# Stores, loads and norms reordered around the units of a three-layer kernel, and the scan's decays clamped on ScalarE

### What does this kernel compute?

```python
seg = a_cum[:, :, :, None] - a_cum[:, :, None, :]
decay = jnp.exp(jnp.where(causal, seg, -jnp.inf))
cb = jnp.einsum('bcqgn,bckgn->bcqkg', cm, bm)
y_diag = jnp.einsum('bcqkg,bcqkgh,bckghp->bcqghp', cb, decay, xdt)
```

```python
q_nope, q_rope = q[..., :MLA_NOPE], rope(q[..., MLA_NOPE:], positions)
q_full = jnp.concatenate([q_nope, q_rope], axis=-1)
```

### Which lines change?

- GpSimd: the four stores of the `mem` stage, the loads of x that lie between them and the norm of x stand ahead of the building of the bias (`d_e`, `d_skew`, `bias`), no longer behind it. The squares of x move to later units of block 3.
- The scan's clamp goes from VectorE (16 instructions at unit 13) to ScalarE (8 at unit 14, 8 at unit 15, a Relu of the negated difference); the exponential, of the negated value, goes from unit 14 to unit 3 of the next group. Tanh and the product behind it go one unit back.
- The transposes of a scan group's output go from units 2 and 4 to 3 and 6 (1 and 4 for the last group), the copies behind them to one unit after.
- Memory attention of the even layer starts at unit 6, not 4; the steps of the short convolution go one to three units back.
- Odd layer: the rotated parts of two heads are loaded, rotated and transposed together (the columns of the weight are ordered for it).
- Ends: gains load on ScalarE's queue, positions early; four warm-up matmuls, not six; the last four units are waited for one by one; half the output is stored from ScalarE's queue.

```diff
-AHEAD = 6
+AHEAD = 4
...
+        for b in range(4):
+            store_tile(halves(d_mem), At(b), b % 2, sums_out, B0["mem"] + b + 3)
+            if b < 2:
+                load_tile(x_v, At(b + 2), b, [(squared, b + 5)])
+        norm(1)
         pool.dma_start(pl_row[:, :, :], halves(io["p"])).then_inc(late_in, 16)
-
         pool.wait_ge(e_built, 3)
         pool.dma_start(d_e[:, 0:H3], e_rows[:, :]).then_inc(bias_in, 16)
...
-        for b in range(4):
-            store_tile(halves(d_mem), At(b), b % 2, sums_out, B0["mem"] + b + 3)
-            if b < 2:
-                load_tile(x_v, At(b + 2), b, [(squared, b + 5)])
-        norm(1)
...
-            if (b, k) in ((2, 6), (2, 7), (3, 3), (3, 4)):
-                n = ((2, 6), (2, 7), (3, 3), (3, 4)).index((b, k))
+            if (b, k) in ((3, 0), (3, 1), (3, 5), (3, 6)):
+                n = ((3, 0), (3, 1), (3, 5), (3, 6)).index((b, k))
...
-            pair_of("ein", 2, i, 1, 8, x3_t, 0, lambda p: mem_job(0, At(0, i, 1), p - 4))
+            pair_of("ein", 2, i, 1, 8, x3_t, 0, lambda p: mem_job(0, At(0, i, 1), p - 6))
...
-                if p == 2 + 2 * h:
+                if p == (3 if n < 3 else 1) + 3 * h:
                     pe.wait_ge(s_tile, n + 1)
                     pe.wait_ge(turn_lo, 2 * (TURN["sy"] + n) + h + 2)
...
+        def decays(n, t):
+
+            act.wait_ge(s_ac, n.times(16, 16))
+            for h in range(HG):
+                d_ = dec[:, t, h * P:(h + 1) * P]
+                last = nc.scalar.activation(d_, d_, ACT.Relu, scale=-1.0,
+                                            bias=acum[:, bass.ds(n.times(HG, 32 * t + h), 1)])
+            last.then_inc(s_min, 1)
+
         def open_decays(n):
-            act.wait_ge(s_min, n.times(1, 1))
-            nc.scalar.activation(dec[:, :, :], dec[:, :, :], ACT.Exp).then_inc(s_dec, 1)
+            act.wait_ge(s_min, n.times(2, 2))
+            nc.scalar.activation(dec[:, :, :], dec[:, :, :], ACT.Exp, scale=-1.0).then_inc(s_dec, 1)
...
-            if p == 3:
+            if p == 3 and g:
+                open_decays(n)
+            if p == 4:
                 act.wait_ge(s_conv, n.times(3, 3))
...
-            if p == 14 and not last_group:
-                open_decays(n + 1)
+            if p in (14, 15) and not last_group:
+                decays(n + 1, p - 14)
...
-        def decays(n):
-
-
-            dve.wait_ge(s_ac, n.times(16, 16))
-            for t in range(TH):
-                for h in range(HG):
-                    d_ = dec[:, t, h * P:(h + 1) * P]
-                    last = nc.vector.tensor_scalar(d_, d_, acum[:, bass.ds(n.times(HG, 32 * t + h), 1)],
-                                                   0.0, ALU.subtract, ALU.min)
-            last.then_inc(s_min, 1)
```

More of the change, by code:

```diff
@@ L213, in program @@
     ybuf, = row_of(WD, ("ybuf", [P, TH, D], F32))
-    (kr, cosn, sinn, ang, ang2, ang3, lz0, lz1, lp0, lp1, lpt0, lpt1, kr_t) = row_of(
+    (kr, cosn, sinn, ang, ang2, ang3, lz0, lz1, lp0, lp1, lpt0, lpt1) = row_of(
         WD + 73 * K, ("kr", [P, TH, 64], F32), ("cosn", [P, TH, 64], F32), ("sinn", [P, TH, 64], F32),
@@ L217, in program @@
         ("lz0", [P, H3], F32), ("lz1", [P, H3], F32), ("lp0", [P, H3], F32), ("lp1", [P, H3], F32),
-        ("lpt0", [P, H3], F32), ("lpt1", [P, H3], F32), ("kr_t", [P, TOK], F32))
+        ("lpt0", [P, H3], F32), ("lpt1", [P, H3], F32))
     lz, lp, lpt = (lz0, lz1), (lp0, lp1), (lpt0, lpt1)
-    kr_pad = place("kr_pad", [P, TH, P], F32, WD + 76 * K)
-    lq0, lq1, lkv0, lkv1, lqk0, lqk1 = row_of(
-        XT + 3 * K, ("lq0", [P, TH, 192], F32), ("lq1", [P, TH, 192], F32),
+    kr_pad = place("kr_pad", [P, TH, 192], F32, WD + 76 * K)
+    kr_t = place("kr_t", [P, 2, TOK], F32, END + 16 * K)
+    lq0, lq1, lrope0, lkv0, lkv1, lqk0, lqk1 = row_of(
+        XT + 3 * K, ("lq0", [P, TH, P], F32), ("lq1", [P, TH, P], F32), ("lrope0", [P, TH, P], F32),
         ("lkv0", [P, TH, 256], F32), ("lkv1", [P, TH, 256], F32),
         ("lqk0", [P, 2 * TOK], F32), ("lqk1", [P, 2 * TOK], F32))
-    lq2 = place("lq2", [P, TH, 192], F32, XT + 14 * K)
+    lq2 = place("lq2", [P, TH, P], F32, XT + 14 * K)
+    lrope = (lrope0, place("lrope1", [P, TH, P], F32, WD + 74 * K + 512))
     lkv2 = place("lkv2", [P, TH, 256], F32, WD + 86 * K)
@@ L229, in program @@
         WD + 60 * K, ("lr0", [P, TOK], F32), ("lr1", [P, TOK], F32),
-        ("lsm", [P, 16], F32), ("rswap", [P, TH, 64], F32))
+        ("lsm", [P, 16], F32), ("rswap", [P, TH, P], F32))
     lr = (lr0, lr1)
@@ L272, in program @@
     x_in = sem("x_in")
+    act_moved = sem("act_moved")
     turned = sem("turned")
@@ L380, in _ @@
         for t in range(TH):
-            for b in (0, 2, 1, 3):
-                s_ = fin_ready if b < 2 else fin_act
-                sp.wait_ge(s_, 2 * t + b % 2 + 1)
+            for b in range(2):
+                sp.wait_ge(fin_ready, 2 * t + b + 1)
                 sp.dma_start(out_v[:, t, b * NBW:(b + 1) * NBW], res[:, b, t, :]).then_inc(fin_out, 16)
-        sp.wait_ge(fin_out, 16 * 8)
+        sp.wait_ge(fin_out, 16 * 4)
+        sp.wait_ge(act_moved, 16 * 5)
     @block.gpsimd
@@ L405, in all_stored @@
                 pool.wait_ge(tile_moved[s], 16 * (count + 1))
-        pool.dma_start(gain[:, 0:122], io["gain_cols"]).then_inc(tile_moved[0], 16)
+        pool.dma_start(posi[:, :], io["positions"]).then_inc(tile_moved[0], 16)
         pool.memset(ident[:, :], 0.0).then_inc(zeroed, 1)
@@ L420, in _ @@
         pool.dma_start(inv[:, :], io["inv"].partition_broadcast(P)).then_inc(small_in, 16)
-        pool.dma_start(posi[:, :], io["positions"]).then_inc(small_in, 16)
         pool.memset(tri[:, :], 1.0).then_inc(mask_ready, 1)
@@ L663, in load_latent @@
                 pool.wait_ge(l_y_ps, J)
-            pool.dma_start(lq[s][:, :, :], q_v[:, :, 192 * J:192 * (J + 1)]).then_inc(at_loaded[s], 16)
+            if J % 2 == 0:
+                j = J // 2
+                if j:
+                    pool.wait_ge(at_loaded[3], AT_LOADS + 16 * j)
+                pool.dma_start(lrope[j % 2][:, :, :], q_v[:, :, 2048 + P * j:2048 + P * (j + 1)])\
+                    .then_inc(at_loaded[3], 16)
+            pool.dma_start(lq[s][:, :, :], q_v[:, :, P * J:P * (J + 1)]).then_inc(at_loaded[s], 16)
             pool.dma_start(lkv[s][:, :, :], kv_v[:, :, 256 * J:256 * (J + 1)]).then_inc(at_loaded[s], 16)
@@ L676, in _ @@
             store_block(kv_v, "ukv", b, 0, At(b), b % 2)
-            if b == 3:
+            if b == 2:
                 for s in range(2):
@@ L717, in last_units @@
         def last_units(u, src, chunk, bank):
-            for n in range(SPLIT_T):
-                pe.wait_ge(lo_ready, u + n + 1 + RING)
             for t in range(TH):
@@ L723, in last_units @@
                 for n in range(SPLIT_T):
+                    if t == 0:
+                        pe.wait_ge(lo_ready, u + n + 1 + RING)
                     for c in range(UCH):
@@ L1036, in short @@
         def short(p, j):
-            if p == 6 + 7 * j:
+            if p == 8 + 7 * j:
                 if j:
@@ L1104, in omem_beside @@
                 pe.wait_ge(r_kr, 1)
-                for t in range(TH):
-                    mm = nc.tensor.transpose(ps_s[:, t * P:(t + 1) * P], kr_pad[:, t, :], ident[:, :])
+                for a in range(2):
+                    at = 64 * (1 - a)
+                    for t in range(TH):
+                        mm = nc.tensor.transpose(ps_s[:, (a * TH + t) * P:(a * TH + t + 1) * P],
+                                                 kr_pad[:, t, at:at + P], ident[:, :])
                 mm.then_inc(pe_once, 1)
@@ L1135, in latent_heads @@
                     pe.wait_ge(at_loaded[J % 3], AT_LOADS + 32 * (J // 3 + 1))
-                    pe.wait_ge(l_rot, J + 1)
+                    if J % 2 == 0:
+                        pe.wait_ge(l_rot, J // 2 + 1)
                     pe.wait_ge(l_pt, J + 1)
@@ L1145, in latent_heads @@
                     mm.then_inc(l_qk_ps, 1)
[L1146 to L1149, removed]
+                    if J % 2 == 0:
+                        for t in range(TH):
+                            mm = nc.tensor.transpose(turn[1][:, t * P:(t + 1) * P], lrope[J // 2 % 2][:, t, :],
+                                                     ident[:, :])
+                        mm.then_inc(l_qr_ps, 1)
                 if q == 1:
                     pe.wait_ge(l_qk, J + 1)
-                    pe.wait_ge(l_qr, J + 1)
+                    pe.wait_ge(l_qr, J // 2 + 1)
                     pe.wait_ge(l_z, J + 1)
-                    q_n, k_n, q_r = lqk[s][:, 0:TOK], lqk[s][:, TOK:2 * TOK], lr[s]
+                    q_n, k_n, q_r = lqk[s][:, 0:TOK], lqk[s][:, TOK:2 * TOK], lr[J // 2 % 2]
                     for out, qw, kw in ((ps_s[:, 0:P], slice(0, P), slice(0, P)),
@@ L1157, in latent_heads @@
                         nc.tensor.matmul(out, q_n[:, qw], k_n[:, kw], start=True, stop=False)
```

(91 more changed lines are left out.)

### What does the profiler show before the change?

One profiled execution on the slowest core, in us unless ns is written; L12 is line 12 of the kernel. 1 busy time (PEld: TensorE's weight loads), 2 busy tenths in 40 slices (PEclk: granted clock), 3 DMA queues, 4 the chain that ended last, 5 costly groups with the idle time before them and its releaser, 6 DMA issues.

```text
span 2757.1 us, 36301 instructions
## 1 busy us (share of the span) xinstructions
PE 2701.6 (98%) x12481; PEld 2245.9 (81%) x12481; DVE 1528.9 (55%) x1866; ACT 1348.6 (49%) x1777; POOL 197.9 (7%) x282
## 2 busy tenths in 40 slices
PE   9799999999999999999999999999999999999998
PEld 7588888888888888888888887887777889888886
DVE  6344455566555555554444654446777755546754
ACT  6344455654444444444444554445455445555543
POOL 2100011100000000000000001101100000121100
PEclk9899999999999999999999999999999999999999
DMA  8766666666655555556666766666666666675564
GB/s 304 244 213 218 220 217 216 202 221 229 225 198 183 195 189 187 190 187 206 206 206 206 246 212 207 219 199 238 202 203 221 236 208 218 220 268 200 174 212 151
DMA packets 161506, 585.48 MB, mean 212 GB/s; under 512 B 18944, under 2 KB 18992, under 8 KB 160640
## 3 DMA queue, kind: packets, MB, share of 16 engines
q1 hardware_dynamic: 134208, 486.07, 53.4%
q0 software_dynamic: 27200, 98.05, 10.7%
HBM read 542.06 MB, written 43.56 MB: 212 GB/s over the span
## 4 chain that ended last, share of the span: by engine, by line
PE 90%; DVE 3%; DMA 3%; ACT 2%; issue 1%; POOL 0%; ACTq 0%; POOLq 0%; DVEq 0%; SPq 0%
PE acc L711 28%; PE acc L713 28%; PE acc L712 28%; DVE cv L2096 1%; PE turn L744 1%; DVE w_lo L1698 1%; ACT w_hi L1214 1%; DMA raw<-stream 1%; PE turn L1010 1%; DVE dec L2071 0%; DMA d_skew<-d_e 0%; DMA m_qkv<-d_mem 0%; PE ps_s L1157 0%; PE ps_s L1158 0%; ACT cv L1503 0%
## 5 line engine op out<-in xcount | busy, mean ns | idle before, releaser
L1698 DVE TENSOR_TENSOR w_lo<-raw,w_hi 128x1024 fp32r<-128x1024 f32 x919 | 1120.9, 1224 | 972.5 <-ACT w_hi L1214 965.1
L1214 ACT ACTIVATE w_hi<-raw 128x1024 fp32r<-128x1024 f32 x919 | 966.7, 1059 | 912.8 <-PE acc L713 882.7
L711 PE MATMUL acc<-w_hi,x_t_hi 128*128 128x512 f32 (+1 forms) x2400 | 954.8, 398 | 1.7 <-DVE w_lo L1698 1.7
L713 PE MATMUL acc<-w_hi,x_t_lo 128*128 128x512 f32 (+1 forms) x2400 | 935.5, 390 | 0.0
L712 PE MATMUL acc<-w_lo,x_t_hi 128*128 128x512 f32 (+1 forms) x2400 | 934.3, 389 | 0.0
L711 PEld LDWEIGHTS acc<-w_hi,x_t_hi 128*128 128x128 f32 x2400 | 452.4, 189 | 92.8 <-DVE w_lo L1698 3.2
L713 PEld LDWEIGHTS acc<-w_hi,x_t_lo 128*128 128x128 f32 x2400 | 451.7, 188 | 93.5
L712 PEld LDWEIGHTS acc<-w_lo,x_t_hi 128*128 128x128 f32 x2400 | 452.5, 189 | 90.4 <-issue 1.9
L711 PE MATMUL acc<-w_hi,ff_t_hi 128*128 128x512 f32 x352 | 137.3, 390 | 0.0
L713 PE MATMUL acc<-w_hi,ff_t_lo 128*128 128x512 f32 x352 | 137.0, 389 | 0.0
L712 PE MATMUL acc<-w_lo,ff_t_hi 128*128 128x512 f32 x352 | 136.9, 389 | 0.0
(11 more groups left out here) (390 smaller groups left out, 2646.5 us busy)
## 6 DMA issues: line engine op xcount, KB each, us to landing
raw<-stream SPq DMA_DIRECT2D x919, 512.0 KB, 4.2
d_in<-tile POOLq DMA_DIRECT2D x20, 512.0 KB, 3.6
d_ev<-tile POOLq DMA_DIRECT2D x20, 512.0 KB, 3.7
d_x<-tile POOLq DMA_DIRECT2D x16, 512.0 KB, 4.8
xin<-d_x POOLq DMA_DIRECT2D x16, 512.0 KB, 7.2
qkv<-d_in POOLq DMA_DIRECT2D x32, 192.0 KB, 3.7
xin<-x POOLq DMA_DIRECT2D x8, 512.0 KB, 7.1
gates<-d_in POOLq DMA_DIRECT2D x8, 512.0 KB, 5.7
```

The costliest lines, as they stand in the source:

```text
L711: nc.tensor.matmul(out, a_hi, w_hi[:, s, w], start=first and c == 0, stop=False)
L713: mm = nc.tensor.matmul(out, a_lo, w_hi[:, s, w], start=False, stop=last and c == UCH - 1)
L1214: nc.scalar.activation(w_hi[:, u.slot, :], raw[:, u.slot, :], ACT.Copy).then_inc(hi_ready, 1)
L1698: nc.vector.tensor_tensor(w_lo[:, s, :], raw[:, s, :], w_hi[:, s, :].bitcast(F32), ALU.subtract).then_inc(lo_ready, 1)
```

### What were the times without the change?

| what | value |
|---|---|
| time, median of 3 (lowest, highest) | 2756.28 us (2755.48, 2757.35) |
| profiled execution: time, span | 2758.86 us, 2757.1 us |
| PE busy | 2701.6 us (98%) |
| DVE, ACT, POOL busy | 1528.9 us (55%), 1348.6 us (49%), 197.9 us (7%) |
| mean granted TensorE clock | 0.993 |
| matmuls in 20 to 40 us | 90 in 20 us |
| PE busy in 80 to 90, 90 to 100, 100 to 110 us | 3.19, 0.00, 7.06 us |
| granted clock in 80 to 90, 90 to 100, 100 to 110 us | 0.88, 0.50, 0.60 |
| PE busy in 1900 to 2200 us | 286.44 us of 300 |

### Did it help?

Faster: a run takes 1.7% less time than it did.

The changed kernel took 2708.47 us (median of four runs, 2706.35 to 2708.75); the kernel before took 2755.89 us beside it. The ratio is 0.9825, with a 95% interval of 0.9808 to 0.9842: 47.4 us faster by the medians, 48.2 us by the ratio (43.5 to 52.9 us by its interval). The profiled run took 2706.35 us, with a span of 2704.8 us.

A forecast was written before the change was run, and what follows sets the result against it. TensorE was taken as the bound, busy 2701.6 of 2757.1 us, so only its 55.5 us of waits could pay. The terms 22 + 9 + 3 + 4 = 38 us gave 2718 us, range 2708 to 2734.

The forecast's parts named there:

- largest term: Stores and norm of x ahead of the bias on GpSimd: TensorE's 19.8 us wait near 83 us goes, 22 us with clock.
- the scan: Three TensorE waits of 3.4 us for transposes' low parts: 7 of 10.2 us saved, 2 more by the clock, 9 us.
- the rest: Start, last units, output queues and fewer transposes together: put at 4 us.
- the reason given for the wait: In the scan, VectorE reaches the low part only after the decays (3.14 us) and three convolution steps; TensorE waits 3.4 us.
- the rival: Norm of x stays late behind squares and last store, 19.8 us remain, clamps delay units: about 2780 us; slower given 0.03.
- sixteen clamps on ScalarE: In the scan, clamps moved to ScalarE cost 4 to 8 us a group, little of it expected on TensorE.
- The clock: In the scan, 2 us more saved by the clock, beside 7 of 10.2 us of waits.
- Memory attention, 3 us forecast: Later start of memory attention saves TensorE's wait of 2.9 us, entered in the sum as 3.

### Why was the prediction right in direction and too small?

The forecast was 38 us faster, 2718 us; the kernel became 47.4 us faster and came to 2708.47 us, at the very bottom of the stated 2708 to 2734 (by the ratio, 0.9825 of 2755.89, it is 2707.7 us, just below it). Its largest term held. The steps that failed are two terms of the sum, the scan (9 us forecast, 16.0 measured) and the rest (4 us forecast, 9.2 measured), and, in the scan, the reason given for the wait.

The main cause of the outcome is the order on GpSimd. Before, the store of the first `mem` tile stood behind the bias transfers; ScalarE waited 24.0 us for that tile's buffer, wrote no weights meanwhile, and TensorE ran dry for 19.8 us. With the stores and the norm of x ahead of the bias, the same point of the program, the first turn of the `out` stage, came 22.7 us earlier (599.3 against 621.9 us); with this order alone put into the old kernel it came at 599.4 us and the kernel took 2733.5 us (ratio 0.9914 to the kernel before, 0.9896 to 0.9933); with the order alone undone in the changed kernel the 19.6 us wait returned and it took 2730.2 us. The forecast of 22 us for this held, and so did its reason: the rival, that the later squares and the last store would leave the wait, did not come about. The norm ran at 99.8 us, in time.

The scan was the largest miss: 9 us forecast, 13.5 us measured between the groups and 2.5 us ahead of the first. The forecast had TensorE wait for a low part that VectorE wrote late, because VectorE first had to do the decays' clamps (3.14 us) and three convolution steps; so the clamps would leave VectorE, and the transposes would stand three units apart instead of two. It left a part of the wait standing (7 of 10.2 us saved). In the trace before, VectorE did not come late from its own clamps: it stood idle ahead of the first convolution step until ScalarE's part of the convolution was done, in the kernel before and after alike. ScalarE in turn had waited for the clamps, 15.1 us in four groups. The waits of the scan stage (us in total, times, longest us), two lines of before and one of after:

```profile
DVE cv L2096 <- ACT cv L1503: 10.0, 4, 2.6
ACT dec L1489 <- DVE dec L2071: 15.1, 4, 4.4
...
DVE cv L2113 <- ACT cv L1527: 11.9, 4, 4.0
```

So the clamps did stand in the way, but on ScalarE's side, and there their 4.9 us on ScalarE took the place of its wait and exponential (3.6 and 1.9 us between two groups). From the squares that ScalarE takes at the end of a group to the end of the third convolution step it was 23.8 us before (1940.44 to 1964.25), 23.0 us after (1910.73 to 1933.74) and 23.8 us with the clamp alone put back on VectorE (1915.85 to 1939.67). The move of the clamp thus brought the low part 0.8 us forward, of a wait of 3.4 us.

What removed the wait is shown by three runs. With the transposes close again and all else changed, TensorE waited 2.6 us a group and the kernel took 2716.0 us; with the transposes apart but Tanh, its product and the clamp back at their old places, it waited 2.1 us and the kernel took 2723.1 us; with only the clamp back, none of these waits remained and it took 2714.2 us. So with the clamp on VectorE two moves were enough together: the transposes apart, and Tanh with its product one unit later, so that the product stands behind the low parts. The forecast named the distance and overlooked the second move. The pair that the forecast counted on, the transposes apart and the clamp moved but Tanh at its old place, did not run; taking the 0.8 us off the 2.1 us gives an estimate of 1.3 us of wait left a group, near what the forecast left standing. The clamp's engine is worth about 0.84 us a group and 2.5 us ahead of the first, about 5 us in all once the other moves are made.

That sixteen clamps on ScalarE cost 4 to 8 us a group without holding TensorE back held: they took 4.9 us, and TensorE had no wait left in the scan. The ScalarE page of the Trainium skill (ScalarE: Activation LUTs, section Rules for kernel authors) names VectorE, not ScalarE, as the place for a relu. For the instructions by themselves the traces agree (3.14 us on VectorE, 4.9 us on ScalarE). The kernel's time went the other way: with the clamps on VectorE a group took about 0.84 us longer, since ScalarE needed less for them (4.9 us) than it had for its wait and the exponential (5.5 us).

The clock was sized too small too. It was put at 2 us for three pauses; in the trace before, five matmuls behind a pause of 3.4 us started about 0.43 us apart, then 0.23, about 1 us lost (5 x 0.2), and pause and slow matmuls together are nearly all of the 4.5 us by which a group grew shorter (57.9 to 53.4). The granted clock of the ten microseconds around that pause was 0.83 of full speed: TensorE went from the lower to the higher of its two levels, 1.2 and 2.4 GHz. The page TensorE: Matmul & The Clock Gate of the Trainium skill (section "Wait — 56ns, not 53.3ns?") gives 426.7 ns and 215.7 ns between the starts of 512-column matmuls at the two; the traces' 0.43 and 0.23 us agree with the first closely and with the second roughly.

Memory attention, 3 us forecast, gave 4.5 us in the two profiled runs, but most of that is not the later start's. In the old kernel with only GpSimd's order changed, the stretch up to its first score product took 52.05 us against 55.25 in the kernel before, and its wait was 1.2 us, not 2.9. Against that run the later start is worth 1.3 us (50.75 us, with the two units taken out). The profiled run of the kernel before was itself 3.0 us above the median. Why that run's wait was longer stays open.

The rest was put at 4 us and gave 9.2: the odd layer's heads, with half as many rotated transposes, 3.1 us; the short convolution 1.7; the last four units 4.4, for which the forecast had no wait and no clock of its own in the sum. With those units waited for together again, the 2.6 us wait returned, the matmuls behind it took 0.43 us each for 3.7 us, and that stretch took 89.32 us as before (89.34), not 84.92. The heads and the short convolution were not undone by themselves, so their causes are argued from where the time fell. Two pieces gave nothing that shows. The start came to the same point at 599.3 us with the earlier loads and fewer warm-up matmuls and at 599.4 us without them. With half of the output stored from ScalarE's queue the end behind the last unit took 13.99 us, against 13.96.

### What carries over to other kernels?

A queue that runs in program order ties unrelated things together: look for the store that frees a buffer behind a chain of transfers whose result is needed much later, and move the store ahead. When a wait of the busiest engine depends on a hook, look at what stands ahead of the awaited instruction in every hook of its engine, and price each move by itself, since two moves may be worth something only together. Before a wait is put down to an engine's own work, look whether that engine stood idle ahead of it, and for whom. Add to a pause of TensorE what the matmuls behind it may lose.

### What did the runs show of the hardware?

A pause of one length did not always lower the clock behind it. In the changed kernel with its transposes close again, the same pause of 2.6 us comes three times, and the windows around the three differ in the granted clock (stretch and its length; busy us of PE, PEld, the engine's weight loads, DVE, ACT, POOL; granted clock; DMA share; GB/s):

```profile
1930.00:1940.00 10.00, 7.42 (x36) 5.89 (x35) 10.00 (x19) 7.23 (x8) 0.00 (x0) 1.00 0.50 172
1985.00:1995.00 10.00, 7.39 (x35) 5.88 (x34) 10.00 (x19) 7.24 (x9) 0.00 (x0) 1.00 0.46 157
2040.00:2050.00 10.00, 7.40 (x30) 5.83 (x29) 10.00 (x21) 7.31 (x8) 0.00 (x0) 0.87 0.39 138
```

Behind the first, matmuls started 0.23 us apart from the second on; behind the third, 0.43 us apart, and that group took 57.06 us where the other two took 55.47 and 55.48. Equal pauses thus cost 2.6 us or some 1.6 us more, and the length of the pause alone doesn't tell which. What decides it is not shown.
